# Gate products of the last four prompt tiles computed in the mixing stage instead of the projection, in a one-core layer kernel (attention, gated delta rule, mixture of experts)

## The chip, the core and the metric

The kernel runs on one core of a Trainium2 chip (TensorE = PE, VectorE = DVE, ScalarE = ACT, GpSimd = POOL, SyncE = SP, which here only issues DMAs). The metric is the device time of one launch in microseconds (us), all in float32. Lines are written L885 for line 885 of the kernel before.

## What is computed

One layer over a prompt of 2048 rows and 64 sample rows, width 1024. Cut to what matters:

```python
u_p = rmsnorm(hp, norm_mix) @ w_in            # projection to 2832 columns
q, k, v, c, z, a, b = split(u_p, IN_SPLITS)   # z: 512 gate columns
o_swa = swa_prompt(q, k, v, sinks)            # windowed attention, 128 keys back
o_gdn, S = gated_deltanet(causal_short_conv(c), z, a, b, ...)
#   inside, per chunk: a triangular solve and a state carried from chunk to chunk;
#   at the end of it:  o = o * silu(z)
hp = hp + concat([o_swa, o_gdn]) @ w_out
hp = hp + hierarchical_moe(rmsnorm(hp, norm_ffn), ...)   # 64 experts, 2 per row
```

The gate z of a row is needed only when that row's output of the delta rule is multiplied, late in the work on its tile.

## The kernel before

There are three stages. Each is a block of five instruction streams with hand-written waits; between blocks stands a barrier, and semaphores are cleared.

**Projection** (`project_in`). `w_in` lies in SBUF whole as `w` (128 partitions x 8 x 2832). The prompt is taken in four steps of 512 rows (`s` = 0 to 3); the rows, normalized and transposed, are in `xt0` or `xt1` (8 x 512, two buffers). Each step runs the list `JOBS`: 12 "conv" jobs and 5 "window" jobs (a slice of 128 columns of w against all 512 rows, L876), then four "values" jobs (128 rows x 144 columns) and four "gate" jobs (128 rows x 512 columns, 8 matmuls each), both L885. A job accumulates 8 matmuls in PSUM bank `job % 4`; DVE or ACT copies it out, and SP stores it to HBM (gates to `S["z"]`, L453). Between the last jobs of a step PE also turns back eight tiles (`back`, L915), ACT copies the first four of them out and DVE the others (L740), and SP stores them. The keys and the queries are scaled by roots that go through HBM: SP sends the roots out and loads them spread (`p_spread<-s_roots`, L413) for the keys first; when DVE has scaled the keys (`scale(s, 1)`, L733) SP loads the spread for the queries, and DVE scales those (`scale(s, 0)`). SP issues everything in one order, so a store that waits holds those behind it. The last step also has the small work on the sample rows.

**Mixing** (`mix_prompt`). Seventeen positions `t`, one tile of 128 rows each (position 5 is the samples, position t after it is tile t-1). At its start, before position 0, stands a chain for the first tile alone: sums of the decays (L2456, L2460), products of keys (L2191), diagonal blocks (L2200), and an inverse built in four levels, each `level_products` (L2210) and `level_update` (L2221) on PE with a DVE step behind each, then `far_products` (L2232) and `far_update` (L2243). In position t PE does the state products (L2263), the window scores (L2345), the key products of position t+1 (`key_products(t + 1)`, L2191), the new values of t (L2300 to L2304), the levels of t+1, and in eight pieces of two matmuls (`project`, L2416) the output projection of tile t-1 with `w_out`. `key_products(t + 1)` waits for the DMA of `kq` of that position. Position 0 has no earlier tile and so no `project` pieces.

SP issues this stage's loads in one order: the gates, keys, values and window of position 0, small constants, keys and values of position 1, the weights (`w_out`, `gain`, `w_route`: 8 DMAs, 4.8 MB), window of position 1, `x` of position 0, 15 DMAs for the samples (2.5 MB), 8 copies from HBM to HBM into the outputs, then keys of position 2 and what follows. At the end of position 0 DVE waits for all weights and multiplies half of `w_out` by a gain (L2152); PE waits for that before the first `project` of position 1.

**Experts** (`moe`): the routed experts, with large weight loads.

Of the kernel before, what the change touches and what calls it, by code (L numbers as in the profile page):

```python
# [16 lines left out]
P = 128  # L17
# [184 lines left out]
def project_in(nc, A, S):  # L202
# [15 lines left out]
    ON_ACT = [k in ("conv", "values") for k, _ in JOBS]  # L218
# [3 lines left out]
    with Phase(nc, "p1_") as ctx:  # L222
# [7 lines left out]
        w = sb("w", [P, KC, DIN])  # L230
# [23 lines left out]
        xt = [sb(f"xt{b}", [P, KC, SN]) for b in two]  # L254
# [48 lines left out]

        def freed(eng, n):

            if n >= 0:
                before = sum(ON_ACT[i % NJ] for i in range(n + 1))
                if ON_ACT[n % NJ]:
# [8 lines left out]
        def _(sp):  # L317
# [14 lines left out]
            sp.dma_start(w[:, :, at:at + wd], w_in[:, :, SOURCE[at]:SOURCE[at] + wd]).then_inc(w_loaded[at], 16)  # L332
# [7 lines left out]
            for at, wd in LOADS[1:5]:  # L340
                sp.dma_start(w[:, :, at:at + wd], w_in[:, :, SOURCE[at]:SOURCE[at] + wd]).then_inc(w_loaded[at], 16)
            sp.dma_start(w[:, :, WV:WAB], w_in[:, :, QKV - KVH * HD:QKV]).then_inc(w_loaded[WV], 16)
            with nc.allow_non_contiguous_dma(reason="16 gate columns of each row"):
                sp.dma_start(w[:, :, WAB:], w_in[:, :, DIN - 2 * H:]).then_inc(w_loaded[WV], 16)
# [72 lines left out]
            for s in range(ST):  # L417
                cols = slice(s * SN, (s + 1) * SN)
                for n in range(NJ + 1):
# [20 lines left out]
                    if n < NJ and JOBS[n][0] == "window":  # L440
                        m, b = JOBS[n][1], win_users(s, JOBS[n][1]) % 2
                        freed(sp, NJ * s + n)
# [7 lines left out]
                    if n < NJ and JOBS[n][0] == "gate":  # L450
                        t = 4 * s + JOBS[n][1]
                        freed(sp, NJ * s + n)
                        sp.dma_start(rows(S["z"], t), zst[t % 2][:]).then_inc(z_out[t % 2], 16)  # L453
                    if n < NJ and JOBS[n][0] == "values":
                        t = 4 * s + JOBS[n][1]
                        freed(sp, NJ * s + n)
# [24 lines left out]
            for b in two:  # L481
                sp.wait_ge(win_out[b], 16 * sum(3 if m == 4 else 1 for s in range(ST) for m in range(5)
                                                if win_users(s, m) % 2 == b))
                sp.wait_ge(z_out[b], 16 * NT // 2)
# [46 lines left out]
        def _(act):  # L531
# [95 lines left out]
            for s in range(ST):  # L627
                for n in range(NJ + 1):
                    job = NJ * s + n
                    kind, k = JOBS[n] if n < NJ else ("", 0)  # L630
# [55 lines left out]
        def _(dve):  # L686
# [55 lines left out]
            def gate_terms():  # L742
                dve.wait_ge(on["gates_in"], 32)
                freed(dve, NJ * (ST - 1) + LAST_VALUES)
# [58 lines left out]
            for s in range(ST):  # L803
                for n in range(NJ + 1):
                    job = NJ * s + n
                    kind, k = JOBS[n] if n < NJ else ("", 0)
# [49 lines left out]
        def _(pe):  # L856
# [14 lines left out]
            def channels(s, at, job, first):  # L871
# [3 lines left out]
                for c in range(KC):  # L875
                    ins = mm(ps[:, job % 4, :], w[:, c, at:at + P], xt[s % 2][:, c, :],  # L876
# [3 lines left out]
            def tokens(s, j, at, wd, job, first):  # L880
# [3 lines left out]
                for c in range(KC):  # L884
                    ins = mm(ps[:, job % 4, 0:wd], xt[s % 2][:, c, j * P:(j + 1) * P], w[:, c, at:at + wd],  # L885
# [32 lines left out]
            def sample(g):  # L918
# [6 lines left out]
                for c in range(KC):  # L925
                    for a in two:
                        at = 512 * (2 * g + a)
                        wd = min(512, DIN - at)
                        ins = mm(ps[a * NS:(a + 1) * NS, 7, 0:wd], xt[ST % 2][:, c, 0:NS], w[:, c, at:at + wd],
                                 start=(c == 0), stop=(c == KC - 1))  # L930
# [51 lines left out]
            for s in range(ST):  # L982
                xt_vec.after(pe, 4 * s + 3)
                xt_act.after(pe, 4 * s + 3)
                for n in range(NJ + 1):
                    job = NJ * s + n
# [16 lines left out]
                    if s == ST - 1 and n == LAST_AT:  # L1003
                        freed(pe, NJ * s + 16)
# [14 lines left out]
                    if n < NJ:  # L1019
                        kind, k = JOBS[n]  # L1020
# [155 lines left out]
def mix_prompt(nc, A, S, O, K):  # L1176
# [3 lines left out]
    with Phase(nc, "p3_") as ctx:  # L1180
# [7 lines left out]
        w_out = sb("w_out", [P, KC, D])  # L1188
# [70 lines left out]

        s_prod = oo[:].rearrange("p h d -> p (h d)").rearrange("p (c m t) -> p c m t", c=2, m=4)  # L1260
# [83 lines left out]
        def _(sp):  # L1344
# [1904 lines left out]
```

## Time and profile before

| | us |
|---|---|
| device time, median of 3 runs | 2317.66 (2311.38 to 2318.38) |
| device time of the profiled execution | 2313.1 |
| span of the profiled execution | 2311.3 |
| PE busy | 2168.4 (94%) |
| DVE / ACT / POOL busy | 1300.2 / 545.9 / 609.7 |
| projection: first instruction to start of mixing | 0 to 705.2 |
| first tile's chain in the mixing stage | 705.2 to 751.0 |
| position 0 of the mixing stage | 751.0 to 791.4 |
| position 1 | 791.4 to 833.1 |

The device time lies 1.8 us above the span. All times in the rows below are us from the start of the span. A float32 matmul stands in the trace as two records, so the 8 matmuls of a job read x16. "idle before <-X" is how long the engine stood still before the row and what ended that. The granted clock of TensorE is 1.00 at 2.4 GHz and 0.50 at 1.2 GHz.

### The profile page before, as it was taken

How to read it: one execution, taken by the hardware profiler on the slowest of the kernel's cores; microseconds unless marked ns; L12 is line 12 of the kernel's file. 1: busy time of each engine (PE TensorE's matmuls, PEld its weight loads, DVE VectorE, ACT ScalarE, POOL GpSimd, SP SyncE). 2: the span in 40 equal slices, each digit the busy share in tenths (PEclk: the TensorE clock that was granted, in tenths of full speed). 3: DMA queues.
4: the chain of work that ended last, by engine and by line, in shares of the span. 5: the costliest groups of instructions: out<-in, count | busy, mean ns of one | idle time of the engine just before them, and what ended most of it. 6: DMA issues, size and time to landing. Idle time of an engine off the chain costs nothing. (4 is left out here: it accounts for less than half of the span.)

```text
span 2311.3 us, 47408 instructions
## 1 busy us (share of the span) xinstructions
PE 2168.4 (94%) x18732; PEld 1180.9 (51%) x18732; DVE 1300.2 (56%) x2678; ACT 545.9 (24%) x1417; POOL 609.7 (26%) x804
## 2 busy tenths in 40 slices
PE   7999999999993899999999999939999999999977
PEld 4454454453453666666666676524444444444433
DVE  4514415323522666565776867456776766767646
ACT  3302202102211444433443443300010010000113
POOL 1020020100010010111022121336655555555452
PEclk9999999999996799999999999959999999999988
DMA  9041041040058322231322321159999999999957
GB/s 313 24 120 69 20 138 37 15 149 13 10 149 228 103 65 74 87 88 57 114 73 65 114 75 37 61 196 349 351 370 364 370 366 376 372 383 364 352 208 304
DMA packets 171953, 405.90 MB, mean 176 GB/s; under 512 B 51187, under 2 KB 92771, under 8 KB 147161
## 3 DMA queue, kind: packets, MB, share of 16 engines
q1 hardware_dynamic: 142423, 350.39, 43.1%
q0 software_dynamic: 23648, 35.19, 4.1%
q10 hardware_dynamic: 5698, 17.67, 2.0%
q8 instruction: 139, 2.28, 0.4%
q14 instruction: 45, 0.37, 0.0%
HBM read 344.98 MB, written 94.80 MB: 190 GB/s over the span
## 5 line engine op out<-in xcount | busy, mean ns | idle before, releaser
L876 PE MATMUL p_ps<-p_xt,p_w 128*128 128x512 f32 x1088 | 474.1, 594 | 0.5 <-issue 0.5
L3131 PE MATMUL p_ps<-p_w_arena,p_x_arena 128*128 128x512 f32 x1024 | 452.0, 595 | 11.1 <-DVE p_x_arena L3033 11.1
L876 PEld LDWEIGHTS p_ps<-p_xt,p_w 128*128 128x128 f32 x1088 | 204.1, 190 | 253.7 <-issue 248.5
L3131 PEld LDWEIGHTS p_ps<-p_w_arena,p_x_arena 128*128 128x128 f32 x1024 | 195.3, 191 | 257.1 <-issue 245.8
L2787 POOL DMA_INDIRECT p_x_arena<-s_hn,p_slot x272 | 275.5, 1013 | 122.3 <-issue 64.8
L2416 PE MATMUL p_ps<-p_w_out,p_mixt 128*128 128x512 f32 x544 | 261.8, 610 | 0.1
L3055 DVE STREAM_TRANSPOSE p_y_arena<-p_y_arena 32x64 f32<-32x64 f32 x1024 | 241.0, 235 | 13.2
L3140 PE MATMUL p_ps<-p_w_arena,p_y_arena 128*128 128x512 f32 x512 | 230.2, 592 | 3.2 <-DVE p_y_arena L3055 3.2
L3140 PEld LDWEIGHTS p_ps<-p_w_arena,p_y_arena 128*128 128x128 f32 x512 | 97.2, 190 | 126.0 <-issue 126.0
L885 PE MATMUL p_ps<-p_w,p_xt 128*128 128x144 f32 (+1 forms) x512 | 146.6, 439 | 0.0
L3033 DVE STREAM_TRANSPOSE p_x_arena<-p_x_arena 128x1024 f32<-128x1024 f32 x66 | 133.9, 2029 | 11.3 <-DMA p_x_arena<-s_hn,p_slot 9.4
L2416 PEld LDWEIGHTS p_ps<-p_w_out,p_mixt 128*128 128x128 f32 x544 | 94.0, 189 | 82.8 <-issue 78.2
L707 DVE TENSOR_SCALAR p_y<-p_ext,p_w_conv 128x512 f32<-128x512 f32 x48 | 23.3, 486 | 190.8 <-ACT p_ext L557 190.8
L2899 ACT ACTIVATE p_y_arena<-p_ps 128x256 f32<-128x256 f32 x64 | 24.5, 383 | 438.6 <-PE p_ps L3131 438.6
L2834 POOL DMA_INDIRECT s_y<-p_y_arena,p_home x66 | 68.8, 1043 | 198.1 <-DMA s_y<-p_y_arena,p_home 75.2
L711 DVE SCALAR_TENSOR_TENSOR p_y<-p_ext,p_w_conv,p_y 128x512 f32<-128x512 f32 x144 | 108.3, 752 | 5.1
L3039 DVE SCALAR_TENSOR_TENSOR p_y_arena<-p_y_arena,p_ps 128x256 f32<-128x256 f32 x64 | 26.9, 420 | 149.7 <-ACT p_y_arena L2899 149.7
L885 PEld LDWEIGHTS p_ps<-p_w,p_xt 128*128 128x128 f32 x512 | 79.9, 190 | 55.2 <-issue 55.2
L557 ACT COPY p_ext<-p_ps 128x512 f32<-128x512 f32 x48 | 28.1, 586 | 296.6 <-PE p_ps L876 296.6
L1479 POOL TENSOR_SCALAR p_ms<-p_ss 128x8 f32<-128x8 f32 x17 | 3.4, 197 | 343.4 <-DVE p_ss L1913 343.4
L2904 ACT COPY p_y_arena<-p_ps 128x512 f32<-128x512 f32 x64 | 37.5, 586 | 200.7 <-PE p_ps L3140 200.7
L500 POOL TENSOR_SCALAR p_ms<-p_ss 128x1 f32<-128x1 f32 (+1 forms) x17 | 6.8, 401 | 260.8 <-ACT p_x L540 154.7
(426 smaller groups left out, 2779.1 us busy)
## 6 DMA issues: line engine op xcount, KB each, us to landing
p_w_arena<-in_w_exp_gate SPq DMA_DIRECT2D x64, 1024.0 KB, 12.2
p_w_arena<-in_w_exp_up SPq DMA_DIRECT2D x64, 1024.0 KB, 14.5
p_w_arena<-in_w_exp_down SPq DMA_DIRECT2D x64, 1024.0 KB, 9.2
p_w_arena<-s_y SPq DMA_DIRECT2D x16, 1024.0 KB, 14.6
p_x<-in_x_prompt SPq DMA_DIRECT2D x30, 512.0 KB, 4.9
p_w<-in_w_in SPq DMA_DIRECT2D x4, 2048.0 KB, 14.4
p_spread<-s_roots SPq DMA_DIRECT2D x16, 512.0 KB, 6.9
s_kv<-p_us SPq DMA_DIRECT2D x32, 256.0 KB, 2.7
```

What stands on the lines that cost most here:

```text
L557: nc.scalar.copy(ext[q % 3][:, CW - 1:], ps[:, job % 4, :]).then_inc(freed_act.sem, 1)
L711: ins = stt(y[:, c, :], src[:, k:k + SN], w_conv[:, c, k:k + 1], y[:, c, :], ALU.mult, ALU.add)
L876: ins = mm(ps[:, job % 4, :], w[:, c, at:at + P], xt[s % 2][:, c, :], start=(c == 0), stop=(c == KC - 1))
L885: ins = mm(ps[:, job % 4, 0:wd], xt[s % 2][:, c, j * P:(j + 1) * P], w[:, c, at:at + wd], start=(c == 0), stop=(c == KC - 1))
L2416: ins = mm(ps[:, 7 - n, :], mixt[t % 2][:, c, :], w_out[:, c, n * 512:(n + 1) * 512], start=(c == 0), stop=(c == KC - 1))
L2787: pool.indirect_dma_start(out=x[b][:, 256 * g:256 * g + 256], out_offset=None, in_=S["hn"].rearrange("t (q k) -> (t q) k", q=4), in_offset ...
L2834: pool.indirect_dma_start(out=S["y"], out_offset=bass.IndirectOffsetOnAxis(ap=home[b][:, 0:1], axis=0), in_=y[b], in_offset=None, bounds_c ...
L2904: nc.scalar.copy(y[b][:, 512:], ps[:, 1 if b else 6, :]).then_inc(y_act.sem, 1)
L3033: nc.vector.transpose(xt[b].rearrange("p c (g r) -> p g c r", g=4), x[bx].rearrange("p (g a c) -> p g c a", g=4, c=KC)).then_inc(xt_ready. ...
L3055: t = nc.vector.transpose(midt[b][32 * q:32 * q + 32, :, 32 * g:32 * g + 32], mid[b][32 * g:32 * g + 32].rearrange("p (q a c) -> p q c a", ...
L3131: t = mm(ps[:, 2 + b, :], xt[b][:, c, :], w_gu[bw][:, :, c, :], start=(c == 0), stop=(c == KC - 1))
L3140: t = mm(ps[:, n if b else 5 + n, :], midt[b][:, c, :], w_dn[bw][:, c, n * 512:(n + 1) * 512], start=(c == 0), stop=(c == FC - 1))
```

## The change

The gate jobs of step 3 (tiles 12 to 15) leave the projection (`LATER`, `job_at`); `index` renumbers the jobs behind them. Their operands must live on, so a tile `room` (128 x 8192) is made ahead of all stages: in the projection it holds the gate columns of the weights and the buffer `xt1`, later `w_out`, and in the experts' stage the gathered rows. `gate_piece(p)`, p = 0 to 15, is a quarter of one tile's product (two matmuls of 512 columns). Pieces 0 to 7 (tiles 12 and 13) go into the first tile's chain, pieces 8 to 15 (tiles 14 and 15) into position 0. ACT copies each finished product to a tile that is idle then and stores it (`last_gates`, `store_gates`). Since `w_out` now lands where the gate weights lay, SP loads the weights only when all four products are done (`gate_done` at 4), and window of position 1 and `x` of position 0 go ahead of that wait. ACT does `spread_inverse(0)` ahead of `far_copy(0)`. The sample rows' last product of the projection is cut into two at the seam between the weight tiles (32 matmuls in place of 16, the same columns).

```diff
+    LATER = [("gate", k) for k in range(4)]
+    def job_at(s, n):
+        return JOBS[n] if n < NJ and not (s == ST - 1 and JOBS[n] in LATER) else ("", 0)
...
-        w = sb("w", [P, KC, DIN])
+        w = sb("w", [P, KC, DIN - H * HD])
+        w_gate = room_out[:, 0:KC * H * HD].rearrange("p (c n) -> p c n", c=KC)
...
-        xt = [sb(f"xt{b}", [P, KC, SN]) for b in two]
+        xt = [sb("xt0", [P, KC, SN]), room_out[:, KC * H * HD:].rearrange("p (c n) -> p c n", c=KC)]
...
-        w_out = sb("w_out", [P, KC, D])
+        w_out = K["room"][:].rearrange("p (c n) -> p c n", c=KC)
+        w_gate = K["room"][:, 0:KC * GH].rearrange("p (c n) -> p c n", c=KC)
+        x_last = K["room"][:, KC * GH:].rearrange("p (c n) -> p c n", c=KC)
...
+            load_window(1)
+            load_x(0)
+            sp.wait_ge(on["gate_done"], 4)
             for dst, src in WEIGHTS:
                 load(dst, src, on["weights_in"])
-            load_window(1)
-            load_x(0)
             for dst, src in SMALL_S:
                 load(dst, src, on["samples_in"])
...
+            def last_gates(j):
+                act.wait_ge(on["gate_done"], j + 1)
+                nc.scalar.copy(z_last[j], ps[:, GATE_BANK[j], :]).then_inc(on["gate_kept"], 1)
+            def store_gates(j):
+                act.wait_ge(on["gate_kept"], j + 1)
+                act.dma_start(rows(S["z"], NT - 4 + j), z_last[j]).then_inc(on["gate_late" if j > 1 else "gate_out"], 16)
...
+            last_gates(0)
             pair_decays(0)
+            last_gates(1)
             pair_decays(1)
+            for j in two:
+                store_gates(j)
             act.wait_ge(on["invt_cleared"], 2)
+            spread_inverse(0)
             far_copy(0)
-            spread_inverse(0)
             spread_corner(0)
...
+            def gate_piece(p):
+                j, first = p // 4, 2 * (p % 4)
+                if p == 8:
+                    masked.after(pe, 0)
+                if p == 12:
+                    qk_read.after(pe, 1)
+                    lt_ready.after(pe, 1)
+                for c in (first, first + 1):
+                    ins = mm(ps[:, GATE_BANK[j], :], x_last[:, c, j * P:(j + 1) * P], w_gate[:, c, :],
+                             start=(c == 0), stop=(c == KC - 1))
+                if p % 4 == 3:
+                    ins.then_inc(on["gate_done"], 1)
```

PE, start of the mixing stage, before: the decay sums (L2456), their rows (L2460), decay differences (L2180), key products (L2191), diagonal blocks (L2200), then level products and updates (L2210, L2221).

```order
L2456 MATMUL p_ps<-p_gates,p_upto 128x128
L2456 MATMUL p_ps<-p_gates,p_after 128x128
L2456 MATMUL p_ps<-p_gates,p_ones 128x128
L2456 MATMUL p_ps<-p_gates,p_upto 128x128
L2460 MATMUL p_ps<-p_upto,p_g_cols 128x128
L2180 MATMUL p_ps<-p_g_rows,k_ident 128x128 x8
L2191 MATMUL p_ps<-p_kq 128x256 x8
L2200 MATMUL p_ps<-p_blocks,p_lt 32x32 x32
L2180 MATMUL p_ps<-p_g_rows,k_ident 128x128 x8
L2210 MATMUL p_ps<-p_inv,p_lt 32x32 x32
L2221 MATMUL p_ps<-p_yc,p_turned 32x32 x32
```

The same place now, from piece 3 on, behind the same five sums; L2490 is `gate_piece` (x2 is one piece), L2239 and L2250 are the decay differences and key products, L2259 the blocks, L2269 and L2280 the levels.

```order
L2490 MATMUL p_ps<-k_room 128x512 x2
L2239 MATMUL p_ps<-p_g_rows,k_ident 128x128 x8
L2490 MATMUL p_ps<-k_room 128x512 x2
L2250 MATMUL p_ps<-p_kq 128x256 x8
L2490 MATMUL p_ps<-k_room 128x512 x2
L2259 MATMUL p_ps<-p_blocks,p_lt 32x32 x32
L2239 MATMUL p_ps<-p_g_rows,k_ident 128x128 x8
L2269 MATMUL p_ps<-p_inv,p_lt 32x32 x32
L2490 MATMUL p_ps<-k_room 128x512 x2
L2280 MATMUL p_ps<-p_yc,p_turned 32x32 x32
```

Pieces 0 to 2 (six matmuls) now stand ahead of the five sums, as PE's first work of the stage; piece 7 stands in the same way behind the products of level 2.

PE in position 0 now, from the scores' second half (L2406) to the update of level 1 of position 1; L2359 to L2363 are the new values, L2371 and L2379 the state and output.

```order
L2406 MATMUL p_ps<-p_ak,p_aq 128x256 x4
L2490 MATMUL p_ps<-k_room 128x512 x4
L2359 MATMUL p_ps<-p_r,p_invt 64x64 x8
L2490 MATMUL p_ps<-k_room 128x512 x2
L2259 MATMUL p_ps<-p_blocks,p_lt 32x32 x32
L2361 MATMUL p_ps<-p_vn,p_lt 64x64 x8
L2490 MATMUL p_ps<-k_room 128x512 x2
L2269 MATMUL p_ps<-p_inv,p_lt 32x32 x32
L2490 MATMUL p_ps<-k_room 128x512 x2
L2363 MATMUL p_ps<-p_r,p_invt 64x64 x8
L2490 MATMUL p_ps<-k_room 128x512 x2
```

Behind them come the update of level 0, state, output and the products of level 1, and then pieces 14 and 15, the last ones. Before, the same rows stood there without the L2490 ones.

SP in the mixing stage, from the values of position 1 on, before:

```order
L1346 DMA p_kv<-s_kv 128x1024
L1346 DMA p_w_out<-in_w_out 64x2x1024 x4
L1346 DMA p_w_out<-in_w_out 128x4x1024
L1346 DMA p_gain<-in_norm_ffn 128x1024
L1346 DMA p_w_route<-in_w_router_group 128x8x8
L1346 DMA p_w_route<-in_w_router_expert 128x8x64
L1346 DMA p_aq<-s_aq 128x4x128
L1346 DMA p_ak<-s_ak 128x2x256
L1346 DMA p_av<-s_av 128x2x128
L1346 DMA p_zs<-s_z 128x512
L1346 DMA p_x<-in_x_prompt 128x1024
L1346 DMA p_s_upto<-in_c_s_upto 128x128
```

And now (the semaphore is printed by the first name that its number had; it is `gate_done`):

```order
L1374 DMA p_zs<-s_z 128x512
L1374 DMA p_x<-in_x_prompt 128x1024
L1374 DMA k_room<-in_w_out 64x2x1024 [waits p1_rate_ready]
L1374 DMA k_room<-in_w_out 64x2x1024 x3
L1374 DMA k_room<-in_w_out 128x4x1024
L1374 DMA p_gain<-in_norm_ffn 128x1024
L1374 DMA p_w_route<-in_w_router_group 128x8x8
L1374 DMA p_w_route<-in_w_router_expert 128x8x64
L1374 DMA p_s_upto<-in_c_s_upto 128x128
```

The weights moved behind a wait for piece 15, and with them all that SP issues later: the rest of the 15 sample loads, the 8 copies, and the keys of position 2 (`p_kq<-s_kq`), which keep their order among themselves.

## Rows read from the trace of the kernel before

**Rows 1.** The page, busy tenths of PE in 40 slices of 57.8 us

```profile
PE   7999999999993899999999999939999999999977
```

**Rows 2.** Timeline of PE, end of the projection: start us, us, engine, line, out<-in, records

```profile
658.74 7.03 PE L885 MATMUL p_ps<-p_w,p_xt 128*128 128x512 f32 x16
...
687.86 7.03 PE L885 MATMUL p_ps<-p_w,p_xt 128*128 128x512 f32 x16
694.73 0.60 PE L915 MATMUL p_ps<-p_ident,p_y 128*128 128x128 f32 x4
```

**Rows 3.** Timeline of SP (issue of DMAs), end of the projection and start of mixing

```profile
648.89 1.29 SPq L413 DMA_DIRECT2D p_spread<-s_roots  x2
...
668.94 1.29 SPq L413 DMA_DIRECT2D p_spread<-s_roots  x2
...
679.09 0.32 SPq L439 DMA_DIRECT2D s_kq<-p_y  x1
...
699.32 0.57 SPq L473 DMA_DIRECT2D s_last<-p_last  x1
705.18 0.37 SPq L1346 DMA_DIRECT2D p_gates<-s_gb  x1
```

**Rows 4.** Timeline of DVE: scaling of the queries, and of w_out at position 0's end

```profile
678.37 2.50 DVE L733 TENSOR_TENSOR p_y<-p_y,p_spread 128x512 f32<-128x512 f32 x4 [9.07 <-DMA p_spread<-s_roots]
...
792.07 2.35 DVE L2152 TENSOR_SCALAR p_w_out<-p_w_out,p_gain_o 128x4096 f32<-128x4096 f32 x1
```

**Rows 5.** Timeline of PE, first tile's chain and position 0

```profile
710.90 0.80 PE L2456 MATMUL p_ps<-p_gates,p_upto 128*128 128x128 f32 x2 [15.57 <-DMA k_ident<-in_c_ident]
...
721.82 1.08 PE L2200 MATMUL p_ps<-p_blocks,p_lt 32*32 32x32 f32 x64 [2.99 <-DVE p_qkt L1814]
...
732.03 0.43 PE L2221 MATMUL p_ps<-p_yc,p_turned 32*32 32x32 f32 x14 [2.13 <-issue]
...
751.04 3.68 PE L2263 MATMUL p_ps<-p_state,p_kq 64*128 64x64 f32 x32
...
762.15 1.11 PE L2300 MATMUL p_ps<-p_r,p_invt 64*64 64x64 f32 x16 [1.75 <-DVE p_s L1941]
...
776.74 1.08 PE L2210 MATMUL p_ps<-p_inv,p_lt 32*32 32x32 f32 x64
```

**Rows 6.** Windows: stretch, length, busy (x) of PE, PEld, DVE, ACT, POOL, PEclk, DMA share, GB/s

```profile
702.00:704.00 2.00, 0.00 (x0) 0.00 (x0) 0.00 (x0) 0.00 (x0) 0.00 (x0) 0.50 0.03 8
...
714.00:715.00 1.00, 1.00 (x14) 1.00 (x16) 0.13 (x1) 0.41 (x2) 0.92 (x1) 0.69 1.08 342
728.00:750.00 22.00, 9.72 (x480) 8.16 (x480) 5.75 (x15) 1.03 (x5) 0.00 (x0) 0.51 0.98 288
```

**Rows 7.** Timeline of PE, position 1

```profile
791.43 2.00 PE L2263 MATMUL p_ps<-p_state,p_kq 64*128 64x64 f32 x32
...
794.18 1.89 PE L2191 MATMUL p_ps<-p_kq 64*128 64x256 f32 x16
...
813.60 0.75 PE L2210 MATMUL p_ps<-p_inv,p_lt 32*32 32x32 f32 x64
814.29 1.98 PE L2416 MATMUL p_ps<-p_w_out,p_mixt 128*128 128x512 f32 x4
```

**Rows 8.** Timeline of SP, loads of the mixing stage

```profile
714.50 3.40 SPq L1346 DMA_DIRECT2D p_w_out<-in_w_out  x5
...
718.96 15.85 SPq L1346 DMA_DIRECT2D p_w_route<-in_w_router_expert  x1
...
740.39 1.36 SPq L1346 DMA_DIRECT2D p_s_upto<-in_c_s_upto  x1
...
762.52 0.58 SPq L1346 DMA_DIRECT2D p_kq<-s_kq  x1
```

**Rows 9.** DMA issues from 700 to 770 us: count, KB each, median us to landing

```profile
p_kq<-s_kq SPq DMA_DIRECT2D x3, 512.0 KB, 5.8
...
p_w_route<-in_w_router_expert SPq DMA_DIRECT2D x1, 256.0 KB, 20.6
```

More of the change, by code:

```diff
@@ L217, in project_in, with index @@
     BACK_BANK = [7, 4, 5]
-    ON_ACT = [k in ("conv", "values") for k, _ in JOBS]
+    LATER = [("gate", k) for k in range(4)]
+    def job_at(s, n):
+        return JOBS[n] if n < NJ and not (s == ST - 1 and JOBS[n] in LATER) else ("", 0)
+    ORDER = [job_at(s, n)[0] for s in range(ST) for n in range(NJ) if job_at(s, n)[0]]
+    ON_ACT = [k in ("conv", "values") for k in ORDER]
+    def index(s, n):
+        return NJ * s + sum(1 for i in range(min(n, NJ)) if job_at(s, i)[0])
     xs = A["x_sample"].rearrange("b t d -> (b t) d")
@@ L302, in n_rows, with columns @@
             return P if t < NT else NS
+        def columns(lo, hi):
+            if WZ <= lo and hi <= WV:
+                return w_gate[:, :, lo - WZ:hi - WZ]
+            assert hi <= WZ or lo >= WV
+            return w[:, :, lo:hi] if hi <= WZ else w[:, :, lo - H * HD:hi - H * HD]
         def freed(eng, n):
             if n >= 0:
-                before = sum(ON_ACT[i % NJ] for i in range(n + 1))
-                if ON_ACT[n % NJ]:
+                before = sum(ON_ACT[i] for i in range(n + 1))
+                if ON_ACT[n]:
                     eng.wait_ge(freed_act.sem, before)
@@ L875, in channels @@
                 for c in range(KC):
-                    ins = mm(ps[:, job % 4, :], w[:, c, at:at + P], xt[s % 2][:, c, :],
+                    ins = mm(ps[:, job % 4, :], columns(at, at + P)[:, c], xt[s % 2][:, c, :],
                              start=(c == 0), stop=(c == KC - 1))
@@ L924, in sample, with pieces @@
                     pe.wait_ge(on["us_ready"], g + 1)
[L925 to L930, printed above, removed]
+                def pieces(a):
+                    at = 512 * (2 * g + a)
+                    end = min(at + 512, DIN)
+                    cuts = [at] + [k for k in (WZ, WV) if at < k < end] + [end]
+                    return [(lo, hi, lo - at) for lo, hi in zip(cuts, cuts[1:])]
+                for both in zip(pieces(0), pieces(1)):
+                    for c in range(KC):
+                        for a, (lo, hi, to) in enumerate(both):
+                            ins = mm(ps[a * NS:(a + 1) * NS, 7, to:to + hi - lo], xt[ST % 2][:, c, 0:NS], columns(lo, hi)[:, c],
+                                     start=(c == 0), stop=(c == KC - 1))
                 ins.then_inc(on["sampled"], 1)
@@ L985, in _ @@
                 for n in range(NJ + 1):
-                    job = NJ * s + n
+                    job = index(s, n)
                     if n in TURN_AT and 4 * s + 4 + TURN_AT[n] < TILES:
@@ L1258, in lg_of @@
             return lg[:, t % 10, :]
+        GATE_BANK = [7, 6, 6, 3]
+        z_last = [pt_flat[:, 0:512], pt_flat[:, 512:1024]] + [mixt[1][:, 4 * j:4 * j + 4, :].rearrange("p c n -> p (c n)")
+                                                              for j in two]
         s_prod = oo[:].rearrange("p h d -> p (h d)").rearrange("p (c m t) -> p c m t", c=2, m=4)
@@ L1763, in _ @@
                 normalize(t)
+                if t == 0:
+                    last_gates(3)
                 output_squares(t)
+                if t == 0:
+                    for j in (2, 3):
+                        store_gates(j)
                 turned_probabilities(t, 0)
@@ L2451, in counts @@
                 earlier(mm, ps[:, 3, :], choices[PLACE_AT[t]], upto, ones).then_inc(on["counts_done"], 1)
+            for p in range(3):
+                gate_piece(p)
             pe.wait_ge(on["first_in"], FIRST_IN)
@@ L2506, in _ @@
                     turn_hn(t - 2)
+                if not back:
+                    gate_piece(13)
                 if front:
@@ L2619, in moe @@
         xt = [cut(x_arena, (R + b) * D, (KC, P)) for b in two]
-        y = [cut(y_arena, b * D, (D,)) for b in two]
-        th = [cut(y_arena, 2 * D + b * DE, (DE,)) for b in two]
-        mid = [cut(y_arena, 2 * D + (2 + b) * DE, (DE,)) for b in two]
-        midt = [cut(y_arena, 2 * D + (4 + b) * DE, (FC, P)) for b in two]
+        y = [cut(y_rows, b * D, (D,)) for b in two]
+        th = [cut(y_arena, b * DE, (DE,)) for b in two]
+        mid = [cut(y_arena, (2 + b) * DE, (DE,)) for b in two]
+        midt = [cut(y_arena, (4 + b) * DE, (FC, P)) for b in two]
         CB, OB = 8, 8
@@ L2664, in moe @@
         home = [sb(f"home{b}", [P, 1], I32) for b in two]
-        gain = cut(y_arena, 2 * D, (D,))
-        diag = [[cut(y_arena, 3 * D + (2 * b + k) * P, (P,)) for k in range(2)] for b in two]
+        gain = cut(y_arena, 0, (D,))
+        diag = [[cut(y_arena, D + (2 * b + k) * P, (P,)) for k in range(2)] for b in two]
         half = sb("half", [P, 2 * H])
```

95 lines of the change are left out of this document (66 added, 29 removed).

## Prediction

> **What bounds the kernel now.** I read the page's slices first. PE is nine tenths busy or more in nearly every slice; the deep holes are slice 12, from 693 us on, and one before the experts [rows 1]. The first hole is this change's place: it holds the end of the projection, the barrier and the first tile's chain. So I then read the timelines there. Until 694.7 PE runs without a gap, and four times it holds 7.03 us for one gate job of the last step; two of the four rows are shown [rows 2]. Then it stands for 15.6 us, and in the chain it waits for DVE and ACT between short pieces of work [rows 5]. In position 1 PE is full again [rows 7]. The question has two halves: how much of the 4 x 7.03 = 28.1 us the projection really loses, and what the moved work, and above all the moved wait on SP, costs in the mixing stage.
>
> **The projection's end: -17 us.** Removing 28.1 us of PE work doesn't shorten the stage by as much, since a chain through HBM stands close behind. The keys' spread roots were issued at 648.9 and the queries' at 668.9, as soon as DVE had scaled the keys [rows 3]. The queries' took until 678.4, when DVE had them: 8.1 us after the second of the two issues [rows 3, 4]. Without gate job 0, DVE isn't held by its copy, and scales the keys at about 649.6 + 8 = 657.6, done at 660.1 (2.5 us, as the queries' [rows 4]). SP then loads the queries' spread at 660.1, DVE has it at about 669.4, and its first quarter is scaled at 670.1. From the first store of queries (679.09) to the last DMA (699.32) SP issues 20 DMAs beside the gates' stores, mostly 0.43 to 0.65 us each [rows 3], 12.2 us together and 12.8 with the gaps. From 670.1 that ends at 682.9, against 699.9 before: 17.0 us. The 5.3 us from there to the first load of mixing (705.18) stay. The cut sample product has the same columns, but more, shorter matmuls at which PE may lose up to 1 us. Bounds: 28.1 us if the roots turn out no limit; 14 us if the last spread takes 3 us more beside the stores. I take 17.
>
> **The first tile's chain: +2 us.** It took 705.2 to 751.0. Pieces 0 to 2 are six matmuls, 6/8 of 7.03 = 5.3 us at 2.4 GHz, 10.5 us at 1.2 GHz, and the granted clock there is 0.50 [rows 6]. They fit under the 5.7 us that PE waits for the constants [rows 5] only at full clock; the clock has risen to a mean of 0.69 in the stretch 714 to 715, 3 to 4 us after PE's start at 710.9 [rows 5, 6], so I take 8.5 us and charge 3. A piece is 1.76 us at full clock. Piece 3 lies in no gap: +1.8. Piece 4 stands in a 1.5 us gap: +0.3. Piece 5 lies under the 3.0 us ahead of the diagonal blocks: 0 [rows 5]. Pieces 6 and 7 stand between level products and update, where DVE leaves 0.5 to 1.2 us: +1.3 each, or +3 at half clock; I take +2.2 each. ACT's new order puts four copies of 0.4 us ahead of `far_copy`, which PE waits for: +0.9. That is +10.4. Against it: in each level's update PE stood for "issue", four times, 7.1 us together (the first is the 2.13 us in rows 5), while SP's weights were on the DMA engines. The weights now come later, and such a gap is 0.4 to 0.7 us when the DMAs are quiet: -5. A clock that is up more often: -3. Sum about +2, with -5 and +9 as ends.
>
> **Position 0 up to piece 15: +7 us.** From its start (751.04) to the end of the products of level 1 (776.74 + 1.08) it took 26.8 us, part of it at half clock. In position 1, with four `project` pieces in it, the same stretch took 22.9 us at full clock (791.43 to 814.35) [rows 5, 7]. Now pieces 8 and 9 stand until both masks are done, 11.1 us after the start as before [rows 5], and the rest runs densely: eight pieces 14.1 us, new values, blocks, levels, state and output 8.7 us. So piece 15 ends 34 us after the start: +7.2; ends +3 and +10. ACT's copies and stores, 0.6 and 0.4 us each, lie beside this.
>
> **The wait on SP: +27 us.** This is the term that decides. Call the end of piece 15 G. Before, the weights were issued from 714.5 on, and the keys of position 2 only at 762.5, 48.0 us later, since everything in between is in SP's one order: the last weight DMA alone held SP 15.9 us, and the samples and copies ran from 740.4 to 762.5 [rows 8]. That was hidden, as the keys were needed at 794.2 [rows 7]. Now the 48.0 us start at G. Off go 5.5 us for window and `x` (734.8 to 740.4), which stand ahead now, and 5 us because the weights had to queue behind keys and values of position 1, whose landing takes 5.8 us [rows 9], and now find the queue empty. That leaves 37.5; the keys land 5.8 us later [rows 9]: G + 43.3. Before, `key_products(2)` started 16.4 us after the place of G (794.18 - 777.82). So PE comes 26.9 us later than it would. Behind it on PE stand the second scores, `turn_mix`, all `project` pieces and the new values of position 1; DVE, ACT and POOL follow. DVE has a wait of its own, for all weights: they land at about G + 20.6 [rows 9] and the scaling takes 2.35 [rows 4], so it would lose some 8 us, but beneath the same 27. Ends: nothing off for the queue, +32; SP never held by a full queue, +16.6 (worked out below).
>
> **After it: +2 us.** While PE stands some 25 us its clock falls to 0.50, as it did between the stages [rows 6], and comes back only after some us of work: half clock costs `key_products` and scores 2 to 4.5 us (3.68 against 2.00 us for the state products [rows 5, 7]); I take 3, less 1 because DVE has already done its first steps of position 1. Later positions get all they need earlier than they use it. The experts' stage only changes addresses: 0.
>
> **The sum.** -17 + 2 + 7.2 + 26.9 + 2 = +21.1. The profiled execution took 2313.1 us, so 2334.2; it lies 4.6 below the median of the runs, which would give 2338.8. I forecast 2335.
>
> The Trainium skill, "TensorE: Matmul & The Clock Gate" (The HAM clock gate), has the array throttled by default and released by activity. By that the pieces would pay for themselves in a sparse chain. The row from 728 to 750, at a granted clock of 0.51 with PE busy 9.7 of 22 us, shows that such sparse work doesn't release it [rows 6]; by the rule at its best the chain's term would be -5 in place of +2.
>
> **Rivals.**
>
> B, the queue drains faster. If SP is never held, it needs 4.5 us for the first weights' issues (714.50 to 718.96), 0.5 for the last, and 22.1 for samples and copies (740.39 to 762.52) [rows 8]: 27.1, and the keys are there at G + 33: +16.6 in place of +26.9, sum +11, 2324. For it: no other load stands in front. Against it: the last weight DMA, the one of many short rows, was held 15.9 us with at most 5 us of older data ahead. The Trainium skill, "DMA: Bandwidth & Descriptors" (Bandwidth), names about 358 GB/s as HBM's limit for a core; at that the 4.8 MB take 13 us, which as an estimate leads near this rival.
>
> C, faster: the keys of position 2 don't bind. If they land before G + 16, PE doesn't stop there; then the weights' wait on DVE costs 7, and the sum is -17 + 2 + 7 + 7 - 1 - 4 (position 0's second half at full clock) = -6: 2307. The point is a landing before G + 16; 27.1 us of pure issues stand against that, so only my reading of the order, or a much earlier G, would bring it. A projection shortened by the full 28.1 with B also ends near 2313.
>
> D, the clock stays low in the chain and the first half of position 0: pieces at 3.5 us. Ten pieces more at 1.76 = +17.6 of which some 5 are in my sum: 2347.
>
> E, the projection doesn't shorten: the roots' trip and SP's stores take as long as before but for the last gates. Then -9 in place of -17: 2343.
>
> **How the numbers follow.** Forecast 0.66, B 0.12, C 0.07, D 0.10, E 0.05. The range leaves out the upper end of D and nearly all of C: 2316 to 2349. Within 0.3% (some 7 us, about what a measurement of this kernel can tell from no change) lie part of B and a little of the forecast's lower side (both ends of the projection and the chain in its favour): 0.15; faster by more 0.09; slower by more 0.76.
>
> **What would show it.** In the new profile: the first load of mixing at about 688; PE's first matmul there before any DMA has landed; piece 15 about 82 us later, at 770; the first `w_out` DMA right behind it; keys of position 2 issued 37 us after that; and in position 1 one wait of PE of 25 to 30 us that ends with DMA `p_kq<-s_kq`, its clock at 0.50 after it. A wait of DVE for the weights stands in the same stretch. The forecast is wrong if PE's longest wait in position 1 is under 15 us, if the last DMA of the projection ends after 688 or before 675, or if the chain takes over 55 us.

## The result and the profile after

The changed kernel takes 2327.88 us (median of 6 runs, 2323.81 to 2329.31), the kernel before 2312.99 in the same 6 rounds (2308.30 to 2318.38): a ratio of 1.0060, 95% interval 1.0042 to 1.0078, slower by 14.9 us. The forecast was 2335, in a range of 2316 to 2349. The profiled execution has a span of 2326.8 us, 15.5 more than before.

The page of the changed kernel, busy tenths of PE in 40 slices (58.2 us each, counted from 0):

```profile
PE   7999999999968499999999999949999999999977
```

Where [rows 1] has one deep hole around the seam of the two stages, the 3 of slice 12, there are two now: the 6 of slice 11 (640 to 698 us) is the seam between the stages, which has come earlier, and the 4 of slice 13 (756 to 815 us) is new.

Timeline of SP, from the last part of the projection to the keys of position 2 (against [rows 3] and [rows 8]):

```profile
647.72 1.37 SPq L430 DMA_DIRECT2D p_spread<-s_roots  x2
659.19 1.62 SPq L430 DMA_DIRECT2D p_spread<-s_roots  x2
...
681.17 0.48 SPq L491 DMA_DIRECT2D s_last<-p_last  x1
686.94 0.37 SPq L1374 DMA_DIRECT2D p_gates<-s_gb  x1
...
766.29 3.67 SPq L1374 DMA_DIRECT2D k_room<-in_w_out  x5
...
771.05 13.26 SPq L1374 DMA_DIRECT2D p_w_route<-in_w_router_expert  x1
791.19 9.51 SPq L1374 DMA_DIRECT2D p_s_state<-in_state_gdn  x8
...
806.46 0.58 SPq L1374 DMA_DIRECT2D p_kq<-s_kq  x1
```

The queries' spread roots are asked for 9.8 us earlier than before, the stage ends 18.2 us earlier (705.18 to 686.94), and SP's weights now start 51.8 us later, at 766.29, the end of piece 15. From there to the keys of position 2 it is 40.2 us.

Timeline of PE (against [rows 5] and [rows 7]). L2490 are the gate pieces, L2532 the first sums of the decays, L2322 the state products that open a position, L2250 `key_products`:

```profile
686.97 7.97 PE L2490 MATMUL p_ps<-k_room 128*128 128x512 f32 x12 [14.67 <-PEq L153]
694.78 0.39 PE L2532 MATMUL p_ps<-p_gates,p_upto 128*128 128x128 f32 x2
...
731.52 3.68 PE L2322 MATMUL p_ps<-p_state,p_kq 64*128 64x64 f32 x32
...
762.56 3.70 PE L2490 MATMUL p_ps<-k_room 128*128 128x512 f32 x8
...
771.18 0.64 PE L2269 MATMUL p_ps<-p_inv,p_lt 32*32 32x32 f32 x51 [0.52 <-DVE p_inv L1906]
777.91 0.43 PE L2269 MATMUL p_ps<-p_inv,p_lt 32*32 32x32 f32 x13 [6.10 <-issue]
...
781.18 3.49 PE L2458 MATMUL p_ps<-p_pt,p_av 128*64 128x512 f32 x8
...
786.93 2.00 PE L2322 MATMUL p_ps<-p_state,p_kq 64*128 64x64 f32 x32
788.77 1.09 PE L2406 MATMUL p_ps<-p_ak,p_aq 64*128 64x256 f32 x8
812.57 3.79 PE L2250 MATMUL p_ps<-p_kq 64*128 64x256 f32 x16 [22.71 <-DMA p_kq<-s_kq]
```

The last row is the forecast's wait: 22.71 us for the keys of position 2, and the products behind it at half clock (3.79 us against 1.89 in [rows 7]). The row at 777.91 is not in the forecast: for 6.10 us PE waited for nothing that the profile shows ("issue"). The profile shows no data and no semaphore that held it. The windows show what else ran (columns as in [rows 6]):

```profile
770.00:780.00 10.00, 3.38 (x136) 2.93 (x136) 1.29 (x3) 0.58 (x1) 1.26 (x2) 0.71 1.03 231
800.00:810.00 10.00, 0.00 (x0) 0.00 (x0) 0.00 (x0) 0.00 (x0) 2.14 (x2) 0.50 0.74 203
820.00:830.00 10.00, 10.00 (x181) 5.83 (x180) 6.51 (x11) 4.63 (x19) 0.00 (x0) 1.00 0.14 45
```

From 770 to 780 the 16 DMA engines are full (share 1.03) with `w_out`, and PE is busy 3.4 of 10 us. From 800 to 810 no compute engine but POOL does anything.

Stage by stage, from the profiled executions of the two kernels and of the experiments below (us; a position counts from its state products to the next one's; "start" is the first load of mixing):

| kernel | start | chain | position 0 | position 1 | the rest | span |
|---|---|---|---|---|---|---|
| before | 705.2 | 45.9 | 40.4 | 41.6 | 1478.2 | 2311.3 |
| changed | 686.9 | 44.6 | 55.4 | 66.8 | 1473.0 | 2326.8 |
| r_before | 704.2 | 48.2 | 42.1 | 41.7 | 1476.5 | 2312.7 |
| e2_wait_only | 704.1 | 39.1 | 49.2 | 62.8 | 1474.7 | 2329.9 |
| e1_keys_first | 688.6 | 47.2 | 55.6 | 41.5 | 1477.2 | 2310.1 |
| e3_gates_left_out | 687.3 | 45.8 | 41.5 | 40.8 | 1478.6 | 2294.0 |
| e4_two_tiles | 691.3 | 42.0 | 44.9 | 41.9 | 1480.2 | 2300.3 |
| e6_no_w_out | 686.9 | 48.7 | 47.8 | 42.4 | 1476.0 | 2301.7 |
| e8_samples_first | 687.7 | 43.6 | 54.7 | 42.7 | 1477.6 | 2306.3 |

### The profile page after: what moved, and what is told of

The parts are those of the page before. It is cut to its first block and busy times, and to the rows that moved or that the text cites. A ratio compares the mean times of both kernels' runs of the same rounds, so it can differ in the third digit from the quotient of the medians.

```text
span 2326.8 us, 47482 instructions
## 1 busy us (share of the span) xinstructions
PE 2169.9 (93%) x18764; PEld 1175.9 (51%) x18764; DVE 1296.9 (56%) x2674; ACT 548.2 (24%) x1421; POOL 611.2 (26%) x804
## 3 DMA queue, kind: packets, MB, share of 16 engines
q8 instruction: 139, 2.28, 0.4%
## 5 line engine op out<-in xcount | busy, mean ns | idle before, releaser
L3228 PE MATMUL p_ps<-p_w_arena,k_room 128*128 128x512 f32 x1024 | 452.0, 594 | 10.8 <-DVE k_room L3130 10.8
L3228 PEld LDWEIGHTS p_ps<-p_w_arena,k_room 128*128 128x128 f32 x1024 | 195.3, 191 | 256.8 <-issue 245.8
L2884 POOL DMA_INDIRECT k_room<-s_hn,p_slot x272 | 276.4, 1016 | 123.6 <-issue 64.4
L2477 PE MATMUL p_ps<-k_room,p_mixt 128*128 128x512 f32 x544 | 263.5, 614 | 0.0
L894 PE MATMUL p_ps<-k_room,p_w 128*128 128x512 f32 x544 | 237.7, 594 | 0.0
L894 PE MATMUL p_ps<-p_xt,p_w 128*128 128x512 f32 x544 | 236.4, 593 | 0.5 <-DVE p_xt L715 0.5
L894 PEld LDWEIGHTS p_ps<-p_xt,p_w 128*128 128x128 f32 x544 | 102.2, 190 | 126.9 <-issue 124.6
L894 PEld LDWEIGHTS p_ps<-k_room,p_w 128*128 128x128 f32 x544 | 101.9, 190 | 126.6 <-issue 123.7
L3130 DVE STREAM_TRANSPOSE k_room<-k_room 128x1024 f32<-128x1024 f32 x66 | 133.7, 2026 | 9.1 <-DMA k_room<-s_hn,p_slot 7.2
L2477 PEld LDWEIGHTS p_ps<-k_room,p_mixt 128*128 128x128 f32 x544 | 94.6, 190 | 83.7 <-issue 79.1
L3001 ACT COPY k_room<-p_ps 128x512 f32<-128x512 f32 x64 | 37.5, 586 | 200.6 <-PE p_ps L3237 200.6
## 6 DMA issues: line engine op xcount, KB each, us to landing
p_w_arena<-in_w_exp_up SPq DMA_DIRECT2D x64, 1024.0 KB, 14.9
```

The source lines that it names most:

```text
L894: ins = mm(ps[:, job % 4, :], columns(at, at + P)[:, c], xt[s % 2][:, c, :], start=(c == 0), stop=(c == KC - 1))
L2477: ins = mm(ps[:, 7 - n, :], mixt[t % 2][:, c, :], w_out[:, c, n * 512:(n + 1) * 512], start=(c == 0), stop=(c == KC - 1))
L2884: pool.indirect_dma_start(out=x[b][:, 256 * g:256 * g + 256], out_offset=None, in_=S["hn"].rearrange("t (q k) -> (t q) k", q=4), in_offset ...
L3001: nc.scalar.copy(y[b][:, 512:], ps[:, 1 if b else 6, :]).then_inc(y_act.sem, 1)
L3130: nc.vector.transpose(xt[b].rearrange("p c (g r) -> p g c r", g=4), x[bx].rearrange("p (g a c) -> p g c a", g=4, c=KC)).then_inc(xt_ready. ...
L3228: t = mm(ps[:, 2 + b, :], xt[b][:, c, :], w_gu[bw][:, :, c, :], start=(c == 0), stop=(c == KC - 1))
```

## The experiments

All but r_before were timed in rounds beside the kernel before (5 executions each, 11 of e1_keys_first and e8_samples_first), in two groups: r_before, e1, e2 and e3, where the kernel before has a median of 2312.32 us, and e4, e6 and e8, where it has 2313.95. Ratios and differences are against the kernel before of the same group. The theory: what the change loses, it loses because SP is held until late in position 0 and the keys of position 2 stand behind.

### The kernel before once more: r_before

> The kernel before, once more, for the scatter of the trace. From the start of position 2 to the end of the span it took 1478.2 us in the trace before and 1473.0 us in that of the changed kernel. If this 5.2 us is scatter between executions, the stretch falls between 1472 and 1479 us here, away from 1478.2 by 2 us or more. If it is the change (other addresses of the rooms, or the sample position), it is again within 1 us of 1478.2.

Measured: 2314.54 us in one run. It shows how far a stage moves by itself: its chain took 2.3 us more than in the first profiled execution and its position 0 1.7 us more, the rest 1.7 less. That lies between my two marks (within 1 us, or 2 us and more), so it decides nothing on the 5.2 us.

### The wait alone: e2_wait_only

The kernel before, gates and all, but SP issues the weights only after position 0 has reached about the place of piece 15.

```diff
-            for dst, src in WEIGHTS:
-                load(dst, src, on["weights_in"])
             load_window(1)
             load_x(0)
+            o_done.after(sp, 0)
+            for dst, src in WEIGHTS:
+                load(dst, src, on["weights_in"])
```

> The kernel before with nothing moved but the loads: window of position 1 and x of position 0 first, then SP waits for the output products of position 0 (the place on PE where piece 15 stands in the changed kernel), then the weights and all behind them. If the held queue is the cost: PE waits in position 1 for keys of position 2, they are issued 40 us after the wait ends and land 6 us later, and the whole is slower than before by 30 us (28 to 34), about 2343 us. If the cost lies in the moved products themselves (clock, longer position 0), this kernel is within 5 us of before.

Measured: 2331.71 us, ratio 1.0089 (1.0074 to 1.0104), +19.4. The wait alone makes the kernel slower by more than the whole change does; so the wait is sufficient. The timeline of PE has the same wait:

```profile
814.28 3.79 PE L2192 MATMUL p_ps<-p_kq 64*128 64x256 f32 x16 [19.02 <-DMA p_kq<-s_kq]
```

and SP's has 39.4 us between the weights and those keys:

```profile
769.10 3.24 SPq L1346 DMA_DIRECT2D p_w_out<-in_w_out  x5
...
808.45 0.58 SPq L1346 DMA_DIRECT2D p_kq<-s_kq  x1
```

But I had expected 28 to 34, near 30. The queue was as long as expected; the place of the wait came 7.6 us earlier than I had reckoned with (769.1 for 776.7), mostly since the chain took 39.1 us in place of 45.9. (Another 3.5 us lie in "the rest", 1474.7 against 1478.2.) The windows of the chain tell why. First e2_wait_only:

```profile
720.00:730.00 10.00, 5.49 (x227) 4.89 (x230) 5.47 (x9) 2.45 (x8) 0.00 (x0) 0.55 0.31 106
730.00:743.00 13.00, 8.64 (x448) 7.49 (x436) 4.17 (x12) 1.25 (x4) 0.00 (x0) 0.50 0.02 4
```

and the kernel before:

```profile
721.00:731.00 10.00, 4.79 (x194) 4.22 (x195) 4.59 (x7) 2.45 (x8) 0.00 (x0) 0.69 1.02 214
731.00:751.00 20.00, 9.72 (x462) 8.28 (x461) 4.86 (x13) 1.35 (x4) 0.00 (x0) 0.50 0.97 289
```

Nearly the same work (462 and 448 matmul records, the 14 more being the end of an update) took 20 us with the DMA engines full and 13 with them quiet, at the same granted clock of 0.50. In the timeline the difference is in PE's waits on "issue". Before, with the weights on their way:

```profile
732.03 0.43 PE L2221 MATMUL p_ps<-p_yc,p_turned 32*32 32x32 f32 x14 [2.13 <-issue]
...
738.10 0.43 PE L2221 MATMUL p_ps<-p_yc,p_turned 32*32 32x32 f32 x14 [2.55 <-issue]
...
742.80 0.43 PE L2221 MATMUL p_ps<-p_yc,p_turned 32*32 32x32 f32 x15 [1.21 <-issue]
```

and in e2_wait_only, without them:

```profile
731.37 1.07 PE L2222 MATMUL p_ps<-p_yc,p_turned 32*32 32x32 f32 x64 [0.55 <-DVE p_yc L1846]
...
735.72 0.44 PE L2222 MATMUL p_ps<-p_yc,p_turned 32*32 32x32 f32 x15 [0.20 <-issue]
...
739.59 0.43 PE L2222 MATMUL p_ps<-p_yc,p_turned 32*32 32x32 f32 x15 [0.38 <-issue]
```

There are four such updates, one per level. Before, they have gaps of 2.13, 2.55, 1.21 and 1.22 us. In e2_wait_only the first two have none (the row at 731.37 is the second, in one piece of 64), and the last two have 0.20 and 0.38. The weights took the gaps with them: in position 0 of e2_wait_only they are 3.07 and 2.64 us, where the kernel before has none above 0.44.

### The queue in another order: e1_keys_first

The changed kernel, with only the five loads of `w_out` behind the wait. They alone overwrite the room of the gate weights.

```diff
-            sp.wait_ge(on["gate_done"], 4)
-            for dst, src in WEIGHTS:
+            for dst, src in WEIGHTS[5:]:
                 load(dst, src, on["weights_in"])
...
+            load_keys(2)
+            load_values(2)
+            sp.wait_ge(on["gate_done"], 4)
+            for dst, src in WEIGHTS[0:5]:
+                load(dst, src, on["weights_in"])
```

> The changed kernel with SP's order mended: gain and router weights, the sample loads, the copies, and keys and values of position 2 are issued ahead of the wait for the gate products; only the five loads of w_out stand behind it. If the held queue is the cost: PE no longer waits for keys of position 2; DVE's wait for the weights remains (w_out, 4 MB, lands about 17 us after piece 15, DVE asks at 13), so position 1 comes some 5 us late instead of 30. Sum -18 -1 +8 +5 = -6 to -10 against before, near 2305. If the queue was only one of several stops behind each other, it stays above before, over 2313.

Measured: 2310.13 us, ratio 0.9991 (0.9982 to 1.0000), -2.2: level with the kernel before, and 0.7% under the changed kernel. The wait for the keys is gone and position 1 is back at 41.5 us. So it is necessary too: the order on SP costs the change about 17 us. That it gained no more than 2, although mixing starts 16.6 us earlier than before, lies in position 0, which still takes 55.6 us for 40.4. Timeline of PE there:

```profile
775.45 0.64 PE L2274 MATMUL p_ps<-p_inv,p_lt 32*32 32x32 f32 x51 [0.52 <-DVE p_inv L1911]
782.46 0.42 PE L2274 MATMUL p_ps<-p_inv,p_lt 32*32 32x32 f32 x13 [6.37 <-issue]
...
785.72 3.36 PE L2463 MATMUL p_ps<-p_pt,p_av 128*64 128x512 f32 x8
```

The gap stands behind the same 51st record as in the changed kernel. In both, `w_out`'s DMAs had been issued some 5 us before.

### No moved products at all: e3_gates_left_out

The projection and the room as in the changed kernel, SP's order as before. The gate products of the last four tiles are left out; those tiles read the gates of four tiles earlier.

```diff
-                load(zs[b][0:r].rearrange("p h d -> p (h d)"), rows(S["z"], d, r), z_in[b])
+                load(zs[b][0:r].rearrange("p h d -> p (h d)"), rows(S["z"], d - 4 if 12 <= d < NT else d, r), z_in[b])
```

> Leaves out the gate products of the last four tiles altogether (those tiles read the gates of four tiles earlier), with SP's order of loads as before: what the projection's end alone is worth. By the step of the prediction: the stage ends 17 to 18 us earlier, not 28, and the rest is as before, 2295 us (2293 to 2298). A rival, that the full 28 us are gained and the mixing stage gives 10 back: the first load of mixing at 677 and the whole near 2295 too; the trace tells them apart (first load of mixing at 687 or at 677).

Measured: 2295.92 us, ratio 0.9934 (0.9920 to 0.9947), -16.4. Mixing starts at 687.3, as in the changed kernel. So 28.1 us of PE work removed are worth 17 to 18, also when nothing is put elsewhere: behind the work stand the roots' trip through HBM and the stores. PE waits for the scaled queries 4.95 us here, 4.98 in the changed kernel.

### Without the load: e6_no_w_out

e1_keys_first without the five loads of `w_out`, and without the waits of DVE and PE for them; the output projection multiplies by what lies in the room.

```diff
             sp.wait_ge(on["gate_done"], 4)
-            for dst, src in WEIGHTS[0:5]:
-                load(dst, src, on["weights_in"])
```

> The reordered kernel (samples, small weights and the keys and values of position 2 ahead of the wait for the gates) with the five loads of w_out left out: the output projection is multiplied by whatever stands in its room, so only the load is missing and no arithmetic. Theory (the 6.4 us in which PE waits for its own instructions late in position 0, and the half clock after them, come from w_out's DMAs filling the 16 DMA engines): that gap falls below 1.5 us, position 0 takes 47 to 49 us instead of 55.6, and the time is 2310 - 7 = 2303 (2299 to 2306). Rival (the gap belongs to the place in the program, and the loads have no part in it): the gap stays over 5 us, 2308 to 2312.

Measured: 2302.35 us, ratio 0.9952 (0.9938 to 0.9965), against 0.9991 with the loads. Position 0 falls from 55.6 to 47.8 us. Timeline of PE at the same instructions:

```profile
775.37 0.64 PE L2273 MATMUL p_ps<-p_inv,p_lt 32*32 32x32 f32 x51 [0.52 <-DVE p_inv L1909]
776.91 0.32 PE L2273 MATMUL p_ps<-p_inv,p_lt 32*32 32x32 f32 x13 [0.90 <-issue]
...
779.12 1.94 PE L2462 MATMUL p_ps<-p_pt,p_av 128*64 128x512 f32 x8 [0.19 <-DVE p_pt L2043]
```

The gap is 0.90 us in place of 6.37, and the products behind it run at 1.94 us in place of 3.36. The place of the gap belongs to the program, its length to the DMAs beside it. The pieces' own price can be estimated too: position 0 is 47.8 us with eight pieces and 41.5 in e3_gates_left_out, so about 6.3 us. It isn't the pieces alone, since in e3 the granted clock is 0.50 from 750 to 760, and here 1.00.

### The samples ahead: e8_samples_first

The changed kernel, with the samples' loads and the copies ahead of the wait, and all weights, then the keys, behind it.

```diff
-            sp.wait_ge(on["gate_done"], 4)
-            for dst, src in WEIGHTS:
-                load(dst, src, on["weights_in"])
...
+            sp.wait_ge(on["gate_done"], 4)
+            for dst, src in WEIGHTS:
+                load(dst, src, on["weights_in"])
```

> The changed kernel with the samples' loads and copies ahead of the wait, and all weights, then the keys and values of position 2, behind it. It takes the 26 us of samples and copies out of the queue behind the weights and leaves the weights' 14 to 20 us in it. Theory (position 2 waits for as long as the queue ahead of its keys is late): keys issued about 22 to 25 us after the last gate piece, at about 790 to 793, PE at position 2's keys 6 us later, about 797, where before stood at 794: 2312 - 18 + 8 + 5 = 2307 to 2314, and no wait for the keys over 5 us. Rival (the samples' DMAs are no part of it, the keys wait for the transfer of w_out itself): as the changed kernel, 2325 or more.

Measured: 2308.48 us, ratio 0.9978 (0.9968 to 0.9988), -5.5. The keys are issued 16.6 us behind the weights, earlier than I had expected, and PE's wait is all but gone:

```profile
789.91 2.00 PE L2250 MATMUL p_ps<-p_kq 64*128 64x256 f32 x16 [0.97 <-DMA p_kq<-s_kq]
```

Its ratio is 0.0013 under that of e1_keys_first, but the intervals overlap, so that it is the faster of the two is not shown. The chain of e1_keys_first took 3.6 us more (47.2 to 43.6), part of which can be scatter: there the small weights were also loaded while the chain ran, and PE waited on "issue" for 3.68 and 1.72 us in it, here for 1.55 and 1.34. Its position 0 still takes 54.7 us, with a gap of 6.06.

### Two tiles: e4_two_tiles

Only the gates of tiles 12 and 13 move, into the chain. Pieces 8 to 15 are dropped, and SP waits for two gates.

```diff
-    LATER = [("gate", k) for k in range(4)]
+    LATER = [("gate", k) for k in range(2)]
...
-            sp.wait_ge(on["gate_done"], 4)
+            sp.wait_ge(on["gate_done"], 2)
...
-                else:
-                    gate_piece(8)
-                    gate_piece(9)
```

> The changed kernel with only tiles 12 and 13 moved (pieces 0 to 7, in the first tile's chain); the gates of tiles 14 and 15 are made in the projection again, and SP's wait is for two gates. Theory (the cost is the SP queue held until late in position 0): the projection ends 15 us earlier than in before (three queries' jobs no longer wait on as much, two stores of gates fewer), the chain is as long as before within 2, SP is let go at about 720, the keys and values of position 2 are issued at about 766, 45 ahead of position 2's start, so no wait; w_out's loads run while DVE and ACT are still in the chain. 2312 - 15 + 0 = about 2297 (2292 to 2304). Rival (holding w_out and what is queued behind it anywhere past the start of the mixing costs its 20 to 30 us): 2310 or more.

Measured: 2299.47 us, ratio 0.9939 (0.9926 to 0.9953), -14.5. SP's rows:

```profile
691.34 0.37 SPq L1374 DMA_DIRECT2D p_gates<-s_gb  x1
...
725.56 3.33 SPq L1374 DMA_DIRECT2D k_room<-in_w_out  x5
...
766.22 0.58 SPq L1374 DMA_DIRECT2D p_kq<-s_kq  x1
```

The queue is as long as in the changed kernel, 40.7 us, but it starts 40.7 us earlier and ends 12.0 us ahead of position 1. The start of mixing is at 691.3: the first two gates bring 13.8 us, about their whole 14.1 of PE work, the other two only 4.4 more (691.3 to 686.9), for which they ask about 6.3 in position 0 and the late `w_out`. The gap is here as well, behind the 51st record at the same place of position 0: 3.51 us, with the DMA engines 0.66 busy from 766 to 771. `w_out`, issued 41 us earlier, is no part of that; the transfers beside it are the last copies and the loads of position 2. So it takes traffic, and not just this load. This version beats both kernels: 0.6% under the kernel before, 1.2% under the changed one.

## Why the prediction was right, and where not

Slower by 0.6% was forecast as the likeliest case, and its cause was the one named: the keys of position 2 behind SP's wait. e2_wait_only shows that the wait is enough, e1_keys_first that without it the loss is gone. By the prediction's steps, in the two profiled executions:

| step | forecast | measured |
|---|---|---|
| the projection's end | -17 | -18.2 |
| first tile's chain | +2 | -1.3 |
| position 0 to piece 15 | +7.2 | +8.0 |
| the wait on SP, to `key_products(2)` | +26.9 | +29.9 |
| from there to position 2 | +2 | +2.3 |
| the rest | 0 | -5.2 |
| sum | +21.1 | +15.5 |

**The projection.** The step held: the queries' scaling was foretold for 669.4 and began at 668.0, the last store was foretold to end at 682.9 and ended at 681.7. (The 20 issues that I summed to 12.2 us come to 11.6 by their rows; it changes the term by half a us.) About one us of the 18.2 may be scatter (r_before starts mixing at 704.2). That behind the removed PE work the roots' trip would bind is seen twice, also with the products left out, so rival E is refuted.

**The chain.** The term was 3.3 us too high, not much more than the 2.3 us by which the chain of the kernel before differs between two runs. The credit of 5 us for the gaps on "issue" was right: 7.1 us before, 2.1 in the changed kernel (0.6 in e2_wait_only). Pieces 0 to 2 took 7.97 us (I had 8.5) and outlasted the wait for the constants: the sums start 7.8 us after the first load of mixing, 5.7 before. That is 2.1 us, for which I had charged 3. Pieces 6 and 7 took 3.09 and 3.51 us and pushed their updates back by 2.1 and 2.5; I had charged 2.2 each. What came out too small is the 3 us that I credited for the clock. With pieces 3 to 5 at my price and 1.0 us for `far_copy`, some 6 us are left for it: the granted clock was 1.00 from 694 to 706 where the kernel before had 0.56 from 704 to 716, and the second decay differences took 1.16 us for 2.08.

The Trainium skill, "TensorE: Matmul & The Clock Gate" (The HAM clock gate), has the array throttled by default and released by activity; at its best that would have made the term -5. The measured -1.3 lies between, and the trace agrees in part: the clock was at 1.00 from 694 to 706, where PE, with pieces 3 to 5 among its work, was busy for 11.2 of 12 us, then 0.84 from 710 to 720, 0.67 from 720 to 730 and 0.50 from 730 to 740.

**The wait on SP.** The cause held and the term was 3 us too small: the queue was 40.2 us long where I had 37.5, and PE had the keys 6.1 us after their issue. SP was held again at the expert router's load, 13.3 us here and 15.9 in [rows 8]; so rival B, a queue that isn't held, is refuted, although no load of SP's stood ahead of the weights. What holds SP there is `w_out` in front, not the load itself: in e1_keys_first, where it goes ahead of `w_out`, the same load holds SP for 2.05 us. DVE had the last of the weights at 789.1, 22.8 us after the first issue. (I had taken the 20.6 us of [rows 9] from that first issue; they count from the last weight DMA's own issue, which came 4.5 us later.) The window from 770 to 780 shows 231 GB/s with the engines full, that from 782 to 787 shows 355. The Trainium skill's limit of about 358 GB/s for a core ("DMA: Bandwidth & Descriptors", Bandwidth), from which I had estimated 13 us for the 4.8 MB, does not bound this load: the engines were full for 10 us far below it, and slice 29 of the profile's page, in the experts' stage, lies above it with 384 GB/s.

What I left out: I credited the chain with the gaps that leave with the weights, and charged nothing where the weights arrive. There, in position 0, PE lost 6.10 us in one gap and part of what follows in the position ran at half clock: from piece 15 to position 1 it took 20.7 us and not 13.6. In the changed kernel this lies under the wait for the keys, and costs nothing more; PE's own wait is therefore 22.7, and not 27 or the 25 to 30 that I gave as the sign. In e1_keys_first it comes to light, and is the reason why a better order alone only reaches par. My -6 to -10 for that run had 8 us more for position 0 and 5 for position 1, where a wait for `w_out` would stand; measured are 15.2 and -0.1. So this gap cost 2 us more than the wait that I expected and that didn't come; the other misses are of the size of the scatter (the start 1.4 us later and the chain 2.3 us longer than I had).

**The rest.** -5.2 us stand against a forecast of 0. The column "the rest" has 1473.0 to 1480.2 us in nine executions, with 1478.2 and 1476.5 for the same kernel. The changed kernel is the lowest, and e2_wait_only with the same late queue next; whether the late samples help there, or it is chance, stays open. It is the largest miss of the sum, and most of the reason why the time lies 7 us under the forecast.

Rival D (clock low in the chain and the first half of position 0) met half of its condition: 0.50 from 730 to 740, yet 1.00 from 740 to 770, where two pieces together took 3.70 us, as at full clock. Rival C needed the keys before G + 16; they landed about 46 us after G in the changed kernel.

## What to carry to other kernels

A tile that takes over the memory of another moves a load behind a wait, and with it everything that the issuing engine has queued behind it; list that queue, with the length of each issue, before the move, and put the loads that the next stage needs first ahead of the wait. A large load cost the matmul engine instruction gaps in both places where it lay here, the chain and position 0: moving it moved that cost and didn't remove it. And of work taken from ahead of a barrier only the part counts down to the next chain that binds: here two gates gave 13.8 of 14.1 us and the other two 4.4, so half of the move was the better kernel.

## What was new about the hardware

PE's gaps on "issue" are waits for its own instructions, which come by DMA and come late when the DMA engines are full. The page has a queue for them (packets, MB, share of 16 engines). In the changed kernel, over the whole span:

```profile
q8 instruction: 139, 2.28, 0.4%
```

2.28 MB in 139 packets are 16 KB each, and in e1_keys_first, in the stretch from 770 to 786 us that holds its gap of 6.37 us, the DMA view shows one packet on that queue:

```profile
q8 instruction: 1, 0.02, 0.5%
```

In a window of 0.2 us the DMA view tells when such a packet starts, and the share how long it takes. In e1_keys_first, from 779.3 to 779.5:

```profile
q8 instruction: 1, 0.02, 41.7%
```

and in e6_no_w_out, without `w_out`, from 774.4 to 774.6:

```profile
q8 instruction: 1, 0.02, 27.8%
```

PE stands at the same record at 776.1 and 776.0 in the two. The packet starts 4.9 us later beside `w_out` (779.4 against 774.5), takes 1.3 in place of 0.9 us, and PE goes on at 782.46 against 776.91. So it isn't the transfer of these 16 KB that is slow, but its start. The timelines of the nine executions show 43 gaps of PE on "issue" between 700 and 835 us, from 0.17 to 6.37 us long. Each ends 1.3 to 1.7 us after a packet on this queue has ended. That ties the gap to the packet; which part of the DMA traffic holds its start back is not shown.

The gap was 6.1 to 6.4 us with `w_out` on all 16 engines (shares of 1.02 to 1.05), 3.51 us with a share of 0.66 (e4_two_tiles) and 0.90 us in e6_no_w_out, at one place of the program; in the updates of the chain 1.2 to 2.6 against 0 to 0.4. The Trainium skill, "Runtime: NRT & Kernel Launch" (Instruction fetch mechanics), has the sequencer fetch blocks of 16 KiB by a DMA queue of its own, at a cost "mostly hidden". The block size agrees with the packets; the cost is hidden here only where the DMA engines have little to do.
